# The weight slabs of a streamed encoder step, laid out row by row for the 16 DMA engines

**Profile.** One profiled execution on the slowest core, in us unless ns is written; L12 is line 12 of the kernel. 1 busy time (PEld: TensorE's weight loads), 2 busy tenths in 40 slices (PEclk: granted clock), 3 DMA queues, 4 the chain that ended last, 5 costly groups with the idle time before them and its releaser, 6 DMA issues.

```text
span 248.6 us, 3043 instructions; the slowest of 8 cores (245.5 to 248.6 us)
## 1 busy us (share of the span) xinstructions
PE 219.0 (88%) x1058; PEld 143.5 (58%) x1058; DVE 209.8 (84%) x258; ACT 178.0 (72%) x228; POOL 13.9 (6%) x20
## 2 busy tenths in 40 slices
PE   0039999996999899999999988999999999999991
PEld 0037745553676466666665554566666669566990
DVE  0742989999899999989997999999898988869972
ACT  3660998795392698888674887976967775788852
POOL 0031409001010000000000000000000000000000
PEclk9999999998999999999999999999999999999999
DMA  5999999999999899999999999999999999999911
GB/s 141 265 355 306 351 337 341 339 347 322 322 324 349 285 290 310 331 349 339 341 341 352 348 332 347 336 347 339 340 328 316 341 347 347 340 343 324 339 44 47
DMA packets 12438, 77.95 MB, mean 314 GB/s; under 512 B 1708, under 2 KB 1708, under 8 KB 3720
## 3 DMA queue, kind: packets, MB, share of 16 engines
q1 hardware_dynamic: 11892, 77.22, 92.1%
q0 software_dynamic: 304, 0.36, 0.7%
q10 hardware_dynamic: 228, 0.18, 0.3%
HBM read 77.42 MB, written 0.34 MB: 313 GB/s over the span
## 4 chain that ended last, share of the span: by engine, by line
PE 48%; DVE 21%; DMA 21%; ACT 4%; issue 2%; SPq 2%; ACTq 0%
DMA w_raw<-in_slabs_dram 21%; DVE w_lo L733 15%; PE z L374 14%; PE z L369 13%; PE z L370 13%; ACT w_hi L578 2%; SPq L341 2%; PE acc L394 2%; PE acc L389 1%; PE acc L390 1%; PE z L390 1%; PE turn_ps L443 1%; PE z L394 1%; PE z L389 1%; DVE stats L764 1%
## 5 line engine op out<-in xcount | busy, mean ns | idle before, releaser
L733 DVE TENSOR_TENSOR w_lo<-w_raw,w_hi 128x1024 fp32r<-128x1024 f32 (+1 forms) x156 | 174.8, 1171 | 15.9 <-ACT w_hi L578 15.1
L578 ACT CAST w_hi<-w_raw 128x1024 fp32r<-128x1024 f32 (+1 forms) x156 | 145.7, 994 | 21.2 <-DMA w_raw<-in_slabs_dram 20.7
L369 PE MATMUL z<-w_hi,act_hi 128*72 128x512 f32 (+2 forms) x144 | 58.8, 408 | 0.8 <-ACT w_hi L578 0.4
L370 PE MATMUL z<-w_hi,act_lo 128*72 128x512 f32 (+2 forms) x144 | 58.0, 403 | 0.0
L374 PE MATMUL z<-w_lo,act_hi 128*72 128x512 f32 (+2 forms) x144 | 47.5, 407 | 4.7 <-DVE w_lo L733 4.5
L369 PE MATMUL z<-w_hi,a_hi 128*72 128x512 f32 (+1 forms) x112 | 42.0, 380 | 0.0
L370 PE MATMUL z<-w_hi,a_lo 128*72 128x512 f32 (+1 forms) x112 | 41.7, 377 | 0.0
L374 PE MATMUL z<-w_lo,a_hi 128*72 128x512 f32 (+1 forms) x112 | 32.7, 379 | 1.7 <-DVE w_lo L733 1.7
L374 PEld LDWEIGHTS z<-w_lo,act_hi 128*72 128x72 f32 (+2 forms) x144 | 21.4, 153 | 19.7 <-DVE w_lo L733 8.5
L369 PEld LDWEIGHTS z<-w_hi,act_hi 128*72 128x72 f32 (+2 forms) x144 | 22.1, 153 | 13.4 <-ACT w_hi L578 1.3
L370 PEld LDWEIGHTS z<-w_hi,act_lo 128*72 128x72 f32 (+2 forms) x144 | 22.0, 153 | 11.2 <-issue 0.4
(11 more groups left out here) (112 smaller groups left out, 142.2 us busy)
## 6 DMA issues: line engine op xcount, KB each, us to landing
w_raw<-in_slabs_dram SPq DMA_DIRECT2D x68, 1024.0 KB, 11.8
w_raw<-in_slabs_dram SPq DMA_DIRECT2D x8, 512.0 KB, 12.7
w_raw<-in_slabs_dram SPq DMA_DIRECT2D x4, 256.0 KB, 13.2
xt<-in_x_t_dram SPq DMA_DIRECT2D x2, 256.0 KB, 5.3
ws<-in_ws_t_dram POOLq DMA_DIRECT2D x1, 288.0 KB, 8.4
out_y_dram<-u SPq DMA_DIRECT2D x1, 144.0 KB
out_y_dram<-u ACTq DMA_DIRECT2D x1, 144.0 KB
col<-in_cols_dram ACTq DMA_DIRECT2D x1, 36.0 KB, 3.4
```

The lines of the kernel that those rows point to most:

```text
L369: pe.matmul(out, hi[:, k], w_hi[:, n % RING, c], start=k == first_k, stop=False)
L370: pe.matmul(out, lo[:, k], w_hi[:, n % RING, c], start=False, stop=False)
L578: act.copy(w_hi[:, s % RING, at], w_raw[:, s % RAW, at]).then_inc(hi_ready, 1)
L733: dve.tensor_tensor(w_lo[:, s % RING, at], w_raw[:, s % RAW, at], fbits(w_hi[:, s % RING, at]), ALU.subtract).then_inc(lo_ready, 1)
```

**Old kernel.**

| what | before |
| --- | --- |
| median of 3 runs | 250.0 us (248.98 to 251.04) |
| the profiled execution | 250.32 us |
| its span, slowest core (core 3) | 248.6 us |
| spans of the 8 cores | 245.5 to 248.6 us |
| TensorE busy | 219.0 us (88%) |
| VectorE busy | 209.8 us (84%) |
| ScalarE busy | 178.0 us (72%) |
| queue q1, share of 16 engines | 92.1% |
| packets, bytes moved | 12438, 77.95 MB, mean 314 GB/s |
| granted TensorE clock, mean of the cores | 0.986 to 0.992 |

**Task.**

```python
z = rmsnorm(x) @ w_in                      # 1024 x 7168: u, v, B, C, h, gA, gB
a = gelu(u) * spatial_gate(layernorm(gelu(v)))
bconv = B * causal_conv3(C * h)
m = sigmoid(gA) * (a @ w_pa) + sigmoid(gB) * (bconv @ w_pb)
x = x + m @ w_o                            # three matrices of 1024 x 1024
xn = rmsnorm(x)
x = x + (silu(xn @ w_gate) * (xn @ w_up)) @ w_down     # 1024 x 2816, 2816 x 1024
y = rmsnorm(x)
```

**Modification.** The slabs are stored as 8 steps of 16 rows. Row (j, e) of a slab in memory holds what goes to partition 8 e + j, and the rows follow each other at 8 KB without padding. The load's source is the same array with the two outer axes exchanged, so the rows are still written to partitions 0 to 127 in order. The kernel's other parts are unchanged.

```diff
 RAW = 6
 RING = 4
-PITCH = SLAB + 2 * P
+STEPS, LANES = P // 16, 16
...
                     at, size, loaded = i * SLAB // 2, SLAB // transfers(n), raw_loaded[slot][i]
+                    rows = slabs[n].rearrange("j e w -> e j w")
                     if n < SLABS - 1:
-                        sp.dma_start(w_raw[:, slot, at:at + size], slabs[n][:, at:at + size]).then_inc(loaded, 16)
+                        sp.dma_start(w_raw[:, slot, at:at + size], rows[:, :, at:at + size]).then_inc(loaded, 16)
                     else:

-                        sp.dma_start(w_raw[:, slot, at:at + W], slabs[n][:, at:at + W]).then_inc(last_loaded[i], 16)
-                        sp.dma_start(w_raw[:, slot, at + W:at + 2 * W], slabs[n][:, at + W:at + 2 * W]).then_inc(loaded, 16)
+                        sp.dma_start(w_raw[:, slot, at:at + W], rows[:, :, at:at + W]).then_inc(last_loaded[i], 16)
+                        sp.dma_start(w_raw[:, slot, at + W:at + 2 * W], rows[:, :, at + W:at + 2 * W]).then_inc(loaded, 16)
...
-    out = np.zeros((SLABS, P, PITCH), np.float32)
+    out = np.zeros((SLABS, STEPS, LANES, SLAB), np.float32)
     for n, cuts in enumerate(ORDER):
         parts = [g[matrix][0, row:row + rows, c:c + width].reshape(rows // P, P, -1, min(W, width))
                  for matrix, row, rows, c, width in cuts]
-        out[n, :, :SLAB] = np.concatenate([p.transpose(1, 2, 0, 3).reshape(P, -1) for p in parts], axis=1)
+        rows = np.concatenate([p.transpose(1, 2, 0, 3).reshape(P, -1) for p in parts], axis=1)
+        out[n] = rows.reshape(LANES, STEPS, SLAB).transpose(1, 0, 2)
     return out
```

**Outcome.** The edit cost 38.1% of the run time.

The kernel with the change takes 346.4 us (median of 4 runs, 343.3 to 349.8) against 250.1 us before (4 runs): 1.381 times the time, with a 95% interval of 1.375 to 1.386. It is 96 us slower. The profiled execution took 343.3 us.

What follows compares the result with a forecast made beforehand. The weight stream together with TensorE was taken to bound the kernel; 250.0 us less 1.5 us for rows coming 3% sooner gave 248.5 us, 8 times in 10 between 244.5 and 253.0 us.

Steps and rivals of the forecast that it cites:

- The weight stream bounds the kernel together with TensorE.: Where the change acts: 16 DMA engines mostly 98 to 100% busy at about 340 GB/s; TensorE needs 2.77 us per slab.
- What it can alter is only how fast the memory answers the 16 engines.: Weight loads: bytes, packets, partitions, instructions and waits stay; only the memory's rate for neighbouring rows may change, with no size known.
- rows 72 KB apart: Weight loads before the change: the distance between the rows that the 16 engines were taken to ask for.
- A small improvement of the rate, about 3%.: Weight loads: rows come 3% sooner, so the three load pieces of the chain, 51.5 us, shrink by 1.5 us.
- A rate 3% lower costs about 6.8 us over the 227 us of streaming less that slack.: Weight stream, the slower case: slack of some 1.4 us, result 255 us; slower by over 1% was given 0.22.
- Adjacent rows fall on the same part of the memory and the engines queue behind each other.: Weight loads, strongest rival: rate 3% lower, about 6.8 us lost, 255 us; slower by over 1% was given 0.22.

**Why the prediction was wrong.**

**The main cause.** The load's source got 16 as its outermost axis instead of 128, and a DMA engine then needs almost twice as long for the same packet: 567 instead of 309 ns for 8 KB (medians of the slowest core). With the rows left in their old order and their padding, and the load alone changed to that form, the kernel took 341.3 us against 250.4 us before, which is 91 of the 96 us lost. The third axis isn't the reason: with 128 outermost and three axes the kernel took 265.3 us, where the kernel before took 264.8 us on that chip.

Why the packets take longer is shown in part. For one pair of loads the reason lies on the side of SBUF, the on-chip memory that the loads write, and not of the memory they read: with each slab cut into eight loads of 16 rows that read the same addresses in the same order, the kernel moved 148 and 163 GB/s (two windows of 20 us) into 16 neighbouring partitions at a time with all DMA engines busy, and 199 and 209 GB/s into 16 spread ones with the engines busy 0.74 and 0.71 of the time. A plain two-axis load cut at partition 64 lost as much as the change (347.3 us where the kernel before took 264.8 us). What isn't shown by a run, but fits these, is the last link to the changed load: that each engine writes eight neighbouring partitions, and the engines then stand two by two at one entrance to SBUF. One core of the changed kernel fits this, too. In a fast stretch (366 to 372 GB/s) its 8 KB packets took 355 ns (median, 60 to 70 us), and the sixteen parts of a slab landed spread over 3.4 to 3.6 us. In a slow stretch (225 GB/s) they took 616 ns, and twelve of the sixteen parts landed within 0.3 us. So in this core the packets take long where the engines run in step. Which engines meet isn't in the trace.

The Trainium skill, in "SBUF — State Buffer", section "Door 1: The DMA port swizzle", says that SBUF has 16 ports for DMA, each serving four neighbouring partitions and the four that lie 32 further on, so that partitions 0 to 63 reach only half of the ports. The trace agrees: cut at partition 64, the stream ran at about 235 GB/s, where that of the kernel before ran at about 340 GB/s on another chip. In "DMA: Bandwidth & Descriptors", section "The descriptor swizzle", the Trainium skill says that a transfer to 128 partitions hands its rows to the engines so that each engine writes one port; the 309 ns of most packets before agree with engines that don't meet, though no run here shows which engine writes which partition. From the 435 GB/s that the same page, in section "Specifications", gives for all 16 ports, eight ports would carry 218 GB/s, an estimate; measured were 225 to 250 GB/s in most slices, with the cut and with the change, and the measurement decides. Why it is more than the estimate isn't shown; engines that are out of step part of the time would do it.

**"The weight stream bounds the kernel together with TensorE."** Right. The loss came through the loads: the DMA part of the chain of waits grew from 51.5 to 264 us and took the place of TensorE's part.

**"What it can alter is only how fast the memory answers the 16 engines."** This is the step that failed: the prediction put the new form of the load at nothing. The rows and partitions are the same, but the load with 16 outermost is carried out differently, probably because its rows are shared out among the engines in another way. The line of the diff that mattered was the reordered source of the load, and the prediction read it as a change of addresses alone. The form alone cost 91 us. Of the addresses, the missing padding alone cost a factor of 1.0034; the new order of rows in a load with 128 outermost was not run. That the engines asked for rows 72 KB apart before was an assumption as well: no run shows which rows they ask for together.

**"A small improvement of the rate, about 3%."** The rate fell by 32% instead, from about 340 to 232 GB/s. No row supported the 3%, nor its sign.

**"A rate 3% lower costs about 6.8 us over the 227 us of streaming less that slack."** The way of reckoning held, the size didn't. At 232 GB/s the 77.22 MB take 333 us, at 340 GB/s 227 us: 106 us more. The kernel lost 96 us. The 10 us between were not taken apart, but neither rate holds for the whole span: before, the stream ran at 296 GB/s from 80 to 100 us, where compute held it back, and after, the slowest core ran at 245 to 249 GB/s from 260 to 320 us.

**"Adjacent rows fall on the same part of the memory and the engines queue behind each other."** This rival pointed the right way, to 255 us, but with another mechanism. With padded rows in the new order the kernel still took 1.280 times the time of before, and with the old order of rows, in the new form of load, 341.3 us. Why padded rows in the new order lose less than the change (322.8 against 346.4 us) was not tested, so the place of the rows may add something in the new form.

**What to carry to other kernels.**

When a load is rewritten, ask which partitions are written at one moment, besides which bytes are read: keep all 128 partitions in the outermost axis of both sides, and if rows are to be reordered, let the host do it so that the source keeps that form. A DMA share near 100% says nothing about the rate (0.99 at 344 GB/s before, 1.02 at 234 GB/s after); look at the GB/s and at the duration of packets of one size, and take packets near twice the shortest time as a reason to ask what the engines wait for. To tell the two ends of a transfer apart, hold the reads and change only the partitions written.

**What the runs showed that was not expected.**

- The same program on the same chip has no fixed rate. In one execution of the changed kernel core 1 climbed from 245 to 371 GB/s, fell to 223 GB/s around gaps in its queue, and rose again to 306 GB/s. Of the cores of that execution one took 300.2 us and another 341.5 us, and in another execution they lay between 270.3 and 343.8 us.
- Cores of one execution differ: from 60 to 70 us, each counted from its own start, core 1 drew 372 GB/s and core 0 232 GB/s.
- The issue of a load on SyncE depends on its form: 328 ns for 128 x 2048, 368 ns for 128 x 2 x 1024, 537 ns for 16 x 8 x 2048 (medians). The number of axes alone doesn't set it, as two loads of 64 x 2048 in a row took 581 ns each.
- Packets of 4 KB carried the stream as well as those of 8 KB: 265.3 us against 264.8 us on the same chip.
